# Expert weights loaded in 48 parts by job, phase and side; first two experts and the zeroing moved into attention

**Trace summary.** The page is one execution under the profiler, slowest core; times in us unless marked ns, Lnnn a source line. Parts: engine busy times, 40 slices in busy tenths (PEclk is TensorE's granted clock), DMA queues, the critical chain, the costliest instruction groups (busy, mean ns, idle before and its releaser), DMA issues.

```text
span 2530.2 us, 28944 instructions
## 1 busy us (share of the span) xinstructions
PE 2362.1 (93%) x10176; PEld 1662.1 (66%) x10177; DVE 968.8 (38%) x1756; ACT 522.6 (21%) x1097; POOL 134.0 (5%) x150
## 2 busy tenths in 40 slices
PE   6999999985689889899999999899999989999999
PEld 2564455642234338668888888576675778888888
DVE  7331256552000023662434433333333354335521
ACT  2200045531111133452111100112212202111100
POOL 1000046200001110000000000000000000000000
PEclk9999999887889999989999999899999999999999
DMA  9301122257977891102222222131121212232220
GB/s 339 126 9 50 33 78 114 77 225 261 382 273 300 289 354 59 42 26 74 77 83 83 84 84 100 67 100 58 41 91 51 65 67 83 92 91 84 84 102 31
DMA packets 81185, 299.24 MB, mean 118 GB/s; under 512 B 9024, under 2 KB 9024, under 8 KB 80464
## 3 DMA queue, kind: packets, MB, share of 16 engines
q1 hardware_dynamic: 75312, 272.14, 31.0%
q0 software_dynamic: 5792, 26.00, 2.7%
HBM read 283.94 MB, written 14.16 MB: 118 GB/s over the span
## 4 chain that ended last, share of the span: by engine, by line
PE 85%; DVE 6%; ACT 3%; issue 3%; SPq 2%; DMA 1%; DVEq 0%; POOL 0%; POOLq 0%; ACTq 0%
PE products L1513 39%; PE products L944 7%; PE products L1123 6%; PE products L1343 6%; PE products L1418 3%; PE products L1361 3%; PE products L1660 2%; PE products L1174 2%; PE products L1595 2%; PE products L1030 1%; PE products L1077 1%; PE products L1252 1%; PE products L1468 1%; PE products L1142 1%; PE products L1087 1%
## 5 line engine op out<-in xcount | busy, mean ns | idle before, releaser
L1513 PE MATMUL products<-normed,weights_and_work 128*128 128x264 f32 (+1 forms) x1520 | 347.7, 384 | 0.0
L1513 PEld LDWEIGHTS products<-normed,weights_and_work 128*128 128x128 f32 x1520 | 288.7, 190 | 49.0 <-issue 3.4
L1756 ACT ACTIVATE weights_and_work<-products 128x256 f32<-128x256 f32 (+4 forms) x243 | 109.4, 466 | 605.9 <-PE products L1513 156.4
L1343 PE MATMUL products<-weights_and_work 128*64 128x512 f32 x768 | 178.3, 625 | 49.7 <-DMA weights_and_work<-in_experts 49.0
L1513 PE MATMUL products<-weights_and_work,mixed 128*128 128x256 f32 (+1 forms) x800 | 182.3, 382 | 0.8 <-ACT weights_and_work L1756 0.8
L1343 PEld LDWEIGHTS products<-weights_and_work 128*64 128x64 f32 x768 | 64.8, 145 | 161.5 <-issue 160.5
L1513 PEld LDWEIGHTS products<-weights_and_work,mixed 128*128 128x128 f32 x800 | 151.9, 190 | 24.3 <-ACT weights_and_work L1756 1.6
L1123 PE MATMUL products<-weights_and_work,normed 128*128 128x512 f32 x352 | 154.8, 601 | 8.4 <-DVE normed L2166 8.4
L1513 PE MATMUL products<-weights_and_work 128*128 128x256 f32 (+1 forms) x672 | 151.0, 385 | 8.2 <-DVE residual L3051 5.2
L1513 PE MATMUL products<-weights_and_work,normed 128*128 128x264 f32 (+1 forms) x704 | 155.6, 383 | 0.0
L1513 PE MATMUL products<-normed,mixed 128*128 128x264 f32 (+1 forms) x672 | 154.2, 383 | 0.0
(11 more groups left out here) (518 smaller groups left out, 2923.6 us busy)
## 6 DMA issues: line engine op xcount, KB each, us to landing
weights_and_work<-in_weights SPq DMA_DIRECT2D x303, 512.0 KB, 4.3
weights_and_work<-in_experts SPq DMA_DIRECT2D x192, 512.0 KB, 5.4
results<-weights_and_work SPq DMA_DIRECT2D x8, 512.0 KB, 5.5
residual<-in_x POOLq DMA_DIRECT2D x1, 2048.0 KB, 15.9
weights_and_work<-in_dft_half POOLq DMA_DIRECT2D x1, 2048.0 KB, 8.5
token_rows<-mixed SPq DMA_DIRECT2D x4, 512.0 KB, 3.1
normed<-results SPq DMA_DIRECT2D x4, 512.0 KB, 6.7
mixed<-results SPq DMA_DIRECT2D x4, 512.0 KB, 7.6
```

What stands on the lines that cost most here:

```text
L1343: m = pe.matmul(ps[UNIT * b:UNIT * (b + 1), side, :], job_t[:, k, UNIT * b:UNIT * (b + 1)], expert_w[b][:, s, at:at + 512], start=(k == 0) ...
L1513: m = pe.matmul(bank(p, n), left(k), right(k), start=(fresh and k == 0), stop=(k == kt - 1), skip_group_check=True)
L1756: act.activation(out, src, ACT.Copy, scale=scale).then_inc(bank_free[p.bank], 1)
```

**Old kernel.**

| what | value |
|---|---|
| median of 3 runs (lowest to highest) | 2528.93 us (2523.74 to 2532.64) |
| the profiled execution: time, span | 2532.06 us, 2530.2 us |
| TensorE busy | 2362.1 us, 93% of the span |
| VectorE, ScalarE, GpSimd busy | 968.8, 522.6, 134.0 us |
| granted clock, mean of the run | 0.961 |
| expert weights, loads of 512 KB from the SyncE queue | 192, median 5.4 us from issue to landing |
| DMA share in 620 to 660, 660 to 700, 780 to 820 us | 0.97, 1.00, 0.70 |
| moved in the same stretches | 361, 388, 275 GB/s |

**Computes.**

```python
N_EXPERTS = 16; TOP_K = 2; D_EXPERT = 512; SEQ = 512; D_MODEL = 1024

def moe(x, router_w, router_b, w1, w3, w2):
    scores = jax.nn.softmax((x @ router_w).astype(F32), axis=-1)
    ...                       # the two best experts of the best group, gates w
    out = jnp.zeros_like(x)
    for e in range(N_EXPERTS):
        h = jax.nn.silu(x @ w1[e]) * (x @ w3[e])
        out = out + gates[:, e:e + 1] * (h @ w2[e])
    return out
```

**Modification.** The loop of 14 experts with 12 tiles each becomes a loop of 42 parts with 4 tiles each (the first six parts are issued ahead of the loop). Parts of two experts that begin in the same job alternate: phase 0 of both sides, phase 1 of both, phase 2 of both. The twelve landing semaphores become four. VectorE makes the tables in another way, and TensorE transposes them with small products ahead of `jobs_ready`. Before each job TensorE reads three landing counts in place of one. The results in memory are zeroed during attention, the second expert's load follows attention's last transposition, and the first gather no longer waits for `jobs_ready`.

```diff
@@ def plan
-    r["ms_meta"], = b.many(1)
+    r["ms_meta"], r["landings"], r["loads"] = b.many(3)
@@ SyncE
+                if n == mod2 + RING + 9:
+                    sp.wait_ge(zero_set, 1)
+                    for i in range(2 * ST):
+                        sp.dma_start(results[i * P:(i + 1) * P, :], zeros).then_inc(results_zeroed, 16)
...
+            def first_of(n):
+                phase, e = n // 2, n % 2
+                for i in range(PHASE_TILES):
+                    s = slots[PHASE_TILES * phase + i]
+                    if n:
+                        sp.wait_ge(e_landed[i], 16 * n)
+                    if e == 0 and phase < 2:
+                        sem_, value = read_by(before + PHASE_TILES * phase + i - RING)
+                        sp.wait_ge(sem_, value)
+                    elif e == 0:
+                        ready(sp, r["w_out"][2 * i + 1])
+                    sp.dma_start(expert_w[e][:, s, :], by_phase[PHASES * e + phase, i]).then_inc(e_landed[i], 16)
+            first_of(0)
+            ready(sp, r["OT", ST - 1][1])
+            for n in range(1, 2 * PHASES):
+                first_of(n)
...
-            with sp.Fori(2, EXPERTS) as it:
-                e = sp.value_load(order_i[0:1, bass.ds(it, 1)], ...)
-                landed_by = sp.value_load(landed_i[0:1, bass.ds(it, 1)], ...)
-                to = sp.value_load(buffer_i[0:1, bass.ds(it, 1)], ...)
-                for i, s in enumerate(slots):
-                    passed_by = sp.value_load(after_i[0:1, i, bass.ds(it, 1)], ...)
+            with sp.Fori(2 * PHASES, LOADS) as it:
+                part = sp.value_load(loads_i[0:1, 0, bass.ds(it, 1)], ...)
+                to = sp.value_load(loads_i[0:1, 1, bass.ds(it, 1)], ...)
+                landed_by = sp.value_load(landed_i[0:1, bass.ds(it, 1)], ...)
+                for i in range(PHASE_TILES):
+                    passed_by = sp.value_load(loads_i[0:1, 2 + i, bass.ds(it, 1)], ...)
                     sp.wait_ge(e_passed, passed_by)
-                    sp.wait_ge(e_landed[s], landed_by)
-                    sp.dma_start(weights_and_work[:, bass.ds(to + s * TILE, TILE)], d["experts"][e, i]).then_inc(e_landed[s], 16)
+                    sp.wait_ge(e_landed[i], landed_by)
+                    sp.dma_start(weights_and_work[:, bass.ds(to + i * TILE, TILE)], by_phase[part, i]).then_inc(e_landed[i], 16)
@@ GpSimd
-            pool.wait_ge(jobs_ready, 1)
...
             gather(slice(0, 1), 1)
+            pool.wait_ge(jobs_ready, 1)
@@ TensorE
+                for n, (p, columns, count) in enumerate(((r["landings"], landing_col, PHASES), (r["loads"], load_col, 6))):
+                    fill(p)
+                    pe.wait_ge(columns_set, n + 1)
+                    for v in range(count):
+                        m = pe.matmul(ps[0:1, p.bank, 64 * v:64 * (v + 1)], columns[:, v:v + 1], ident[:, 0:64], start=True, stop=True)
+                    finish(p, m)
...
-                    landing = pe.value_load(landing_i[0:1, bass.ds(it, 1)], ...)
+                    landing = [pe.value_load(landing_i[0:1, phase, bass.ds(it, 1)], ...) for phase in range(PHASES)]
@@ VectorE, ahead of jobs_ready
-                link(tt_(over, bcast(first, 1, JOBS), bcast(lane[:, 0:JOBS], 2, EXPERTS), ALU.is_le))
-                link(tt_(over, over, bcast(landing_e, 1, JOBS), ALU.mult))
-                link(dve.tensor_reduce(landing_f, over, AX_X, ALU.max))
+                link(stt(load_base, sooner, float(PHASES), within, ALU.mult, ALU.add))
+                for phase in range(PHASES):
+                    ins = stt(load_no[:, phase], same, float(phase), load_base, ALU.mult, ALU.add)
...
+                dve.tensor_reduce(landing_col, load_t, AX_X, ALU.max).then_inc(columns_set, 1)
...
+                for v, of in enumerate((load_ids, buffer_e, after_e)):
+                    link(tt_(load_t, load_hot, of, ALU.mult))
+                    link(dve.tensor_reduce(load_col[:, v:v + 1], load_t.rearrange("p g e -> p (g e)"), AX_X, ALU.add))
...
+                ts(load_col[:, 3:6], lane[:, 1:4], load_col[:, 2:3], None, ALU.add).then_inc(columns_set, 1)
```

More of the change, by code:

```diff
@@ L60 @@
 EXPERT_TILES = 12
+PHASES, PHASE_TILES = 3, 4
+LOADS = 16 * PHASES
 UNIT = 64
@@ L446, in two_blocks @@
         unused_row = tiny[:, 425:426]
-        buffer_of = tiny[:, 460:460 + EXPERTS]
+        side = tiny[:, 460:460 + EXPERTS]
         sub_ms, sub_ln, sub_rs = (tiny[:, a:a + HEADS] for a in (428, 432, 436))
@@ L498, in two_blocks @@
         sq_a = piece(arena, 0, KT, T2)
+        sq_2 = piece(arena, 17176, KT, S)
         mix_flat = mix[:, :, :].rearrange("p k t -> p (k t)")
@@ L523, in two_blocks @@
         token_no = arena[:, 18520:18520 + S]
-        zeros = arena[:, 19040:19040 + D]
+        zeros = h_flat[:, D:2 * D]
         last_hot = arena[:, 20064:20064 + S]
@@ L527, in two_blocks @@
         result_f, slot_t = arena[:, 13760:13760 + JOBS], arena[:, 13790:13790 + JOBS]
[L528 to L536, removed]
+        same_t, sooner_t = piece(arena, 14000, EXPERTS, EXPERTS), piece(arena, 14260, EXPERTS, EXPERTS)
+        sooner, first, same, within, load_base = (arena[:, a:a + EXPERTS] for a in range(15640, 15720, EXPERTS))
+        load_no, landing_e = piece(arena, 15720, PHASES, EXPERTS), piece(arena, 15768, PHASES, EXPERTS)
+        begun_e, load_t, load_hot = arena[:, 15816:15832], piece(arena, 15832, PHASES, EXPERTS), piece(arena, 15880, PHASES, EXPERTS)
+        after_e, buffer_e = piece(arena, 15928, PHASES, EXPERTS), piece(arena, 15976, PHASES, EXPERTS)
+        load_col, landing_col = arena[:, 16024:16030], arena[:, 16030:16033]
+        landed_i_f = arena[:, 16292:16292 + LOADS]
+        load_ids = piece(arena, 16040, PHASES, EXPERTS)
+        landing_i = piece(arena, 16100, PHASES, 64).bitcast(I32)
+        loads_i = piece(arena, 17644, 6, 64).bitcast(I32)
+        landed_i = arena[:, 18028:18028 + LOADS].bitcast(I32)
         gather_f = arena[:, 18470:18470 + JOBS]
@@ L632, in two_blocks @@
             "token_rows_stored", "places_ready", "gather_indices_set", "result_indices_set"))
-        e_landed = [sem(f"expert_tile_in_{i}") for i in range(RING)]
-        e_passed, order_set = sem("expert_tiles_passed"), sem("expert_order_set")
+        e_landed = [sem(f"expert_tile_in_{i}") for i in range(PHASE_TILES)]
+        e_passed, order_set, columns_set = sem("expert_tiles_passed"), sem("expert_loads_set"), sem("table_columns_set")
         rows_turned, hid_turned, hid_taken = sem("job_rows_transposed"), sem("hidden_transposed"), sem("hidden_taken")
@@ L769, in _ @@
                 load(n)
+                if n == mod2 + RING + 9:
+                    sp.wait_ge(zero_set, 1)
+                    for i in range(2 * ST):
+                        sp.dma_start(results[i * P:(i + 1) * P, :], zeros).then_inc(results_zeroed, 16)
             slots = [(before + i) % RING for i in range(EXPERT_TILES)]
-            for i, s in enumerate(slots):
[L773 to L781, removed]
+            by_phase = d["experts"].rearrange("e (g i) p t -> (e g) i p t", g=PHASES)
+            def first_of(n):
[14 more added lines that the diff above has]
+                first_of(n)
             for t in range(ST):
@@ L785, in _ @@
                 sp.dma_start(token_rows[t * P:(t + 1) * P, :], rows[:, t, :]).then_inc(rows_stored, 16)
-            for s in slots:
-                sp.wait_ge(e_landed[s], 16)
-                sp.dma_start(expert_w[1][:, s, :], d["experts"][1, slots.index(s)]).then_inc(e_landed[s], 16)
             sp.wait_ge(jobs_ready, 1)
@@ L792, in _ @@
             sp.wait_ge(order_set, 1)
-            with sp.Fori(2, EXPERTS) as it:
[L794 to L798, removed]
+            with sp.Fori(2 * PHASES, LOADS) as it:
+                part = sp.value_load(loads_i[0:1, 0, bass.ds(it, 1)], min_val=0, max_val=LOADS - 1)
+                to = sp.value_load(loads_i[0:1, 1, bass.ds(it, 1)], min_val=0, max_val=(2 * RING - PHASE_TILES) * TILE)
+                landed_by = sp.value_load(landed_i[0:1, bass.ds(it, 1)], min_val=0, max_val=16 * LOADS)
+                for i in range(PHASE_TILES):
+                    passed_by = sp.value_load(loads_i[0:1, 2 + i, bass.ds(it, 1)], min_val=1, max_val=MAX_JOBS * EXPERT_TILES)
                     sp.wait_ge(e_passed, passed_by)
-                    sp.wait_ge(e_landed[s], landed_by)
-                    sp.dma_start(weights_and_work[:, bass.ds(to + s * TILE, TILE)], d["experts"][e, i]).then_inc(e_landed[s], 16)
+                    sp.wait_ge(e_landed[i], landed_by)
+                    sp.dma_start(weights_and_work[:, bass.ds(to + i * TILE, TILE)], by_phase[part, i]).then_inc(e_landed[i], 16)
             sp.wait_ge(results_zeroed, 16 * 2 * ST)
@@ L844, in _ @@
                 pool.wait_ge(mod_added, j // 2 + 1)
-            pool.wait_ge(jobs_ready, 1)
-            n_jobs = pool.value_load(n_jobs_i[0:1, 0:1], min_val=MIN_JOBS, max_val=MAX_JOBS)
```

(65 more changed lines are left out.)

**Outcome.** Run time went up by 0.83%.

The changed kernel takes 2551.27 us (median of 4 runs, 2549.66 to 2554.11) against 2530.02 us for the kernel before on the same chip (2523.74 to 2532.64). The ratio is 1.0083, with a 95% interval of 1.0065 to 1.0101: slower by 0.8%, about 21 us. The profiled execution took 2554.11 us, with a span of 2552.3 us.

A forecast was written before the change was run, and what follows sets the result against it. The prediction took SyncE's cost of issuing expert loads to bound the expert jobs. The last job starting at about 914 instead of 904.09 us, with nothing net ahead of the jobs, gave 2529 + 10 = 2539 us, range 2512 to 2554.

The forecast's parts named there:

- SyncE's loop became too dear: SyncE's expert-load loop: issuing an expert in parts of four tiles costs 21.9 us, against 17.3 us today.
- The first three changes end some 9 us later: Expert jobs: with the dearer issue, the first three changes of experts end some 9 us later than today.
- the stall at the fifth job gives 6 us back: Expert jobs: the stall at the fifth job shrinks and gives 6 us back.
- The last job: End of the expert jobs: the last job, which starts at 904.09 us today, starts at about 914.
- The first job still starts near 593: Routing to expert jobs: a sooner gather gains some 3 us, the longer table chain takes them; start stays near 593.
- Moving the zeroing: Before routing: earlier zeroing takes DMA work out of routing, where no wait ends last on it; no gain claimed.
- the longer table chain and the sooner gather: Ahead of the first job: the gather gains some 3 us, and the longer chain of tables before jobs_ready takes them.
- The strongest way to the other side: Expert loop: cheaper turns let loads keep pace, alternation removes about 30 of 49 us of waits, 2499 us; faster 0.22.
- the old step of 1.25 us a tile: SyncE's load loop: 1.25 us between tile issues, read as the cost of issuing because SyncE waits for nothing there.

**Why the prediction was right, and which terms were off.**

**The main cause, as predicted: SyncE's loop became too dear.** The change cuts the loop of 14 experts into 42 parts, and each turn reads its tables and jumps back. In the changed kernel a part of four tiles takes 7.46 us of issue, 22.4 us for an expert, where the kernel before took about 17.5 us; SyncE waits for no landing in it. This late issue makes TensorE wait 59.1 us for expert weights in place of 49.0, and the expert products are longer by 14.7 us. The prediction had said 21.9 against 17.3. With three of the seven reads of a turn taken away and all else kept, the kernel took 2516.14 us instead of 2551.27, faster than the kernel before (2531.22 in those runs). With six reads more in each turn of the kernel before, and nothing else of the change, it took 2544.69. The Trainium skill, page "DMA: Bandwidth & Descriptors", section "Anatomy of one DMA — SWDGE (gpsimd) path", says that DMA engines do not wait on semaphores and that any such wait happens on the issuing sequencer ahead of dispatch. The loop's rows agree as to the place: the waits for passed tiles stand on SyncE (19.6 us in four of them), and all that follows in its order stands behind them.

**The time.** Forecast were 2539 us and a range of 2512 to 2554; 2551.27 came, near the upper end. The direction was right; the rise was about 21 us, not 10.

**"The first three changes end some 9 us later, the stall at the fifth job gives 6 us back."** (By the prediction's count, the job that starts at 754.53 us before.) The fifth job started at 734.44 us against 723.07, 11.4 us later and so near the 9 forecast, but only because two errors met, which is luck. Counted from the first job it came 21.3 us later: three changes of both sides need 18 parts, and at 7.46 us a part these are 134.3 of the 151.1 us. The first job started 10.0 us sooner, which hid half of that. This term was the most mis-sized. From the fifth job to the last the loss was 1.3 us, so nothing was given back. The last job started at 916.60, where the prediction had about 914.

**"The first job still starts near 593."** It starts at 583.37. This step was wrong. Work on the output products ahead of routing starts at 512.3 to 513.3 us in the three kernels with the old placement and at 501.2 to 504.9 in the three with the new one. Moving the zeroing had been taken to change no wait that ends last. SyncE issues the zeroing between two loads of weights, and behind it GpSimd waits 32.0 us for weights in attention, against 21.2 us before:

```profile
412.24 8.75 SPq L778 DMA_DIRECT2D results<-normed  x8
```

```profile
419.00 2.89 POOL L841 TENSOR_SCALAR normed<-weights_and_work,tiny 128x1024 f32<-128x1024 f32 x1 [21.18 <-DMA weights_and_work<-in_weights]
```

This shifts GpSimd's work against VectorE's; the other rows are below. Of the 8.5 us in the profiled pair (513.25 - 504.77), 2.0 stood already where VectorE's product shown below starts (428.25 against 426.27), that product saved 2.1 (2.51 against 0.43), and the rest was not traced. Zeroing was not moved alone in a run, so its share isn't separated, and that it is the cause is likely, not shown. From routing's last product to the first job the longer table chain and the sooner gather nearly cancel, as predicted: 13.9 us (583.37 - 569.48), against 15.3 before (593.34 - 578.05).

**Left out of the sum: the tail.** The loads of the results stand behind the expert loop in the same queue. In the changed kernel the loop issues its last tile at 929.37 us, 12.8 us after the last job's start, the results follow at once, and the last of them lands 13.5 us after its issue:

```profile
929.37 0.35 SPq L817
...
934.01 13.47 DMA mixed<-results
947.50 1.24 DVE normed L2653
```

From the last job's start to the last output transpositions it took 32.2 us, against 24.6 before. The prediction ended at the last job's start and missed these 7.6 us. Late issue is 3.1 us of them: the first load of the results went out 13.4 us after the last job's start (929.99 - 916.60), against 10.3 before (914.20 - 903.89), where SyncE had waited 6.9 us for stores into the results. The loads also took longer to land, a median of 10.6 us against 7.6 for those into `mixed`; the cause of this was not separated. With three reads fewer in a turn the stretch still took 29.7 us (918.45 - 888.77).

**The strongest way to the other side** was that turns cost less than the rows said and alternation removes waits, for 2499 us. Turns cost slightly more (22.4 us an expert, not 21.9). But its second half has something to it: with three reads of a turn taken away, so that a part costs 5.75 us to issue, the changed kernel is faster by 10 us (2516.14) than the kernel before with the passed counts likewise read once a turn (2526.46). These two differ in all the rest of the change, so this isn't the alternation alone. At the dear issue the alternation brought nothing: with experts loaded whole, one after the other, in the same 42 turns, the kernel took 2552.86 us.

**A reading of the prediction that was incomplete.** It read the old step of 1.25 us a tile as the cost of issuing, since SyncE waited for nothing. That it was: with an addition in place of the read the changed kernel's step fell from 1.26 to 0.69 us. But it was not the only limit. With most of the reads taken out of the kernel before, the time fell by 5 us only; the busiest slices reached 410 to 414 GB/s, where the old step allows 416, and SyncE waited 156 us for passed tiles in place of 67.5. The limits thus seem to have stood at about the same place, so making issue dearer hurt and making it cheaper hardly helped.

**What to carry to other kernels.**

Before a loop of loads is cut into finer parts, price a turn of it on the issuing queue by two rows of the trace: the step between two issues inside a turn and across a turn. Bytes per turn over that time are the most that the loop can load. Here four tiles in 7.46 us are 281 GB/s, against 360 before (12 tiles in 17.5 us), and time was lost; with three reads fewer, 5.75 us a turn or 365 GB/s, time was won. Where the border lies was not measured. Values that follow from one another are better added in a register than read: that alone was worth 35 us here. And what comes behind such a loop on the same queue starts late with it.

**What the runs showed of the hardware.**

- **A table read on SyncE cost about 0.6 us more than an addition.** The step from tile to tile was 1.26 us with a read in it and 0.69 with an addition in its place. Six more reads in a turn of the kernel before made it 3.4 us longer (20.9 against 17.5), also about 0.6 us a read.
- **Behind a wait TensorE ran at its lower clock, so many waits cost more than a few long ones.** After a wait of 7.03 us in the changed kernel the mean granted clock (the value ahead of the last two) was 0.50, the level of 1.2 GHz, where the products began, and 0.99, the level of 2.4 GHz, where the same 32 products ended, by the view of windows:

```profile
632.57:636.57 4.00, 4.00 (x10) 1.25 (x12) 0.00 (x0) 0.00 (x0) 0.00 (x0) 0.50 0.88 322
```

```profile
638.57:642.57 4.00, 4.00 (x20) 1.14 (x16) 0.00 (x0) 0.00 (x0) 0.00 (x0) 0.99 0.97 333
```

  The kernel before waited five times in phases one and two; eight tiles of each side behind such a wait took 15.4 to 16.6 us, against 13.9 without one. The changed kernel waited ten times in phases one and two and eight times in phase three. Four tiles of each side that take some 7.1 us without a wait took 8.8 to 10.1 us after waits of 3.0 to 7.2 us, part of it also the pace of arriving tiles; after waits of 1.9 and 2.1 us they took 7.1 and 7.4 us. The mean over a long stretch does not show this, as it counts the waits too. From the first job to about the fifth it was 0.86 in the kernel before and 0.82 in the changed one, as in these lines, each from its own kernel, but also 0.81 with experts loaded whole in 42 turns, where the products were 13.5 us shorter than in the changed kernel:

```profile
594.00:724.00 130.00, 96.95 (x438) 36.90 (x436) 6.05 (x16) 15.47 (x23) 11.42 (x30) 0.86 0.87 323
```

```profile
584.00:735.00 151.00, 110.21 (x436) 37.28 (x434) 6.04 (x16) 15.15 (x23) 11.45 (x30) 0.82 0.81 278
```

- **A two-input product of VectorE took as long as the GpSimd addition beside it.** In attention, VectorE's product of 128x256, which runs four times, took 0.43 us alone. In the kernel before it took 2.44 to 2.51 us three times, each time within 0.2 us of the start of a GpSimd addition, as these lines of the two engines' timelines show:

```profile
428.25 2.51 DVE L2385 TENSOR_TENSOR weights_and_work<-weights_and_work,tiny 128x256 f32<-128x256 f32 x1 [2.83 <-ACT tiny L1868]
```

```profile
428.13 2.34 POOL L843 TENSOR_TENSOR normed<-normed 128x1024 f32<-128x1024 f32 x1
```

  In the changed kernel it happened twice (2.50 and 2.51 us), since the second product was through before GpSimd's work started:

```profile
426.27 0.43 DVE L2408 TENSOR_TENSOR weights_and_work<-weights_and_work,tiny 128x256 f32<-128x256 f32 x1 [3.50 <-ACT tiny L1891]
```

```profile
427.87 2.84 POOL L857 TENSOR_SCALAR normed<-weights_and_work,tiny 128x1024 f32<-128x1024 f32 x1 [32.03 <-DMA weights_and_work<-in_weights]
```

  The Trainium skill, page "GPSIMD Engine Reference", section "Key points", says that GpSimd shares its SBUF interfaces with VectorE, with contention for VectorE instructions that have two SBUF inputs. The traces agree, with 0.43 us alone and about 2.5 us beside an addition.
